# Loading the transposed input in three pieces in place of five, in a hybrid decoder layer on eight cores

**Trace summary.** The page is one execution under the profiler, slowest core; times in us unless marked ns, Lnnn a source line. Parts: engine busy times, 40 slices in busy tenths (PEclk is TensorE's granted clock), DMA queues, the critical chain, the costliest instruction groups (busy, mean ns, idle before and its releaser), DMA issues.

```text
span 145.8 us, 2880 instructions; the slowest of 8 cores (144.3 to 145.8 us)
## 1 busy us (share of the span) xinstructions
PE 137.0 (94%) x1052; PEld 123.7 (85%) x1052; DVE 87.4 (60%) x203; ACT 92.2 (63%) x214; POOL 77.9 (53%) x102
## 2 busy tenths in 40 slices
PE   7779999999999799999999999999999999999980
PEld 7667999999999589999879999998999786888740
DVE  0435994456995988999267817763487516200682
ACT  4249796999789999998179046863299257000430
POOL 2005433085963979389959972092906698500111
PEclk9999999999999999999999999999999999999997
DMA  3999999994999944765852879999600082000044
GB/s 82 222 255 305 293 362 350 319 340 132 314 256 286 296 157 146 161 192 175 250 147 55 239 151 150 262 326 352 237 7 0 0 325 109 4 0 0 0 162 162
DMA packets 9749, 27.62 MB, mean 189 GB/s; under 512 B 1604, under 2 KB 2408, under 8 KB 9736
## 3 DMA queue, kind: packets, MB, share of 16 engines
q1 hardware_dynamic: 8744, 23.25, 52.6%
q10 hardware_dynamic: 992, 4.20, 10.4%
HBM read 26.05 MB, written 1.51 MB: 189 GB/s over the span
## 4 chain that ended last, share of the span: by engine, by line
PE 42%; ACT 20%; issue 7%; DVE 7%; POOL 4%; ACTq 1%; POOLq 0%; DVEq 0%
PE pa L530 22%; PE pj L530 19%; ACT w_hi L836 5%; POOL w_lo L448 3%; ACT prob L836 2%; ACT prob L910 2%; ACT m_t L836 2%; ACT m_hi L836 2%; DVE s_sb L1238 1%; PE pa L687 1%; ACT pa L866 1%; DVE o_nat L1356 1%; DVE w_lo L1111 1%; ACT L1023 1%; DVE o_nat L1352 1%
## 5 line engine op out<-in xcount | busy, mean ns | idle before, releaser
L448 POOL TENSOR_TENSOR w_lo<-w_raw,w_hi 128x256 fp32r<-128x256 f32 x56 | 47.7, 883 | 30.0 <-ACT w_hi L836 30.0
L530 PE MATMUL pj<-h_hi,w_hi 128*128 128x260 f32 (+2 forms) x176 | 52.4, 298 | 2.2 <-DVE h_lo L1126 1.9
L530 PE MATMUL pj<-h_lo,w_hi 128*128 128x260 f32 (+2 forms) x176 | 50.7, 288 | 0.0
L530 PE MATMUL pj<-h_hi,w_lo 128*128 128x260 f32 (+2 forms) x176 | 50.6, 288 | 0.0
L530 PEld LDWEIGHTS pj<-h_hi,w_hi 128*128 128x128 f32 x176 | 33.1, 188 | 4.7 <-DVE w_lo L1111 1.5
L530 PEld LDWEIGHTS pj<-h_hi,w_lo 128*128 128x128 f32 x176 | 33.1, 188 | 0.0
L530 PEld LDWEIGHTS pj<-h_lo,w_hi 128*128 128x128 f32 x176 | 33.1, 188 | 0.0
L836 ACT ACTIVATE w_hi<-w_raw 128x1024 fp32r<-128x1024 f32 (+1 forms) x33 | 30.5, 934 | 1.8 <-DMA w_raw<-in_weights 1.6
L1111 DVE TENSOR_TENSOR w_lo<-w_raw,w_hi 128x1024 fp32r<-128x1024 f32 (+1 forms) x19 | 20.6, 1090 | 2.7 <-ACT w_hi L836 2.7
L530 PE MATMUL pa<-w_hi,y_hi 128*128 128x512 f32 x32 | 12.7, 397 | 0.0
L530 PE MATMUL pa<-w_lo,y_hi 128*128 128x512 f32 x32 | 12.5, 390 | 0.0
(11 more groups left out here) (205 smaller groups left out, 282.4 us busy)
## 6 DMA issues: line engine op xcount, KB each, us to landing
w_raw<-in_weights SPq DMA_DIRECT2D x24, 512.0 KB, 6.3
w_raw<-in_weights SPq DMA_DIRECT2D x10, 256.0 KB, 8.9
early_raw<-in_weights SPq DMA_DIRECT2D x4, 512.0 KB, 15.7
bias<-in_bias ACTq DMA_DIRECT2D x2, 768.0 KB, 7.8
late_raw<-in_weights SPq DMA_DIRECT2D x3, 512.0 KB, 6.0
x_g<-in_xt SPq DMA_DIRECT2D x3, 388.0 KB, 10.1
m_t<-in_mt SPq DMA_DIRECT2D x2, 512.0 KB, 4.2
res<-in_x_rows ACTq DMA_DIRECT2D x1, 1024.0 KB, 17.5
```

The costliest lines, as they stand in the source:

```text
L448: last = pool.tensor_tensor(w_lo[slot][:, cols], raw[:, cols], w_hi[slot][:, cols].bitcast(F32), ALU.subtract)
L530: return pe.matmul(out, lhsT, rhs, start=start, stop=stop)
```

**Timings so far.**

| | us |
|---|---|
| median of three runs | 147.85 |
| lowest of them | 147.2 |
| profiled execution, its own time | 147.59 |
| span of its slowest core (page) | 145.8 |
| spans of all cores | 144.3 to 145.8 |
| TensorE busy | 137.0 (94%) |
| ScalarE busy | 92.2 (63%) |
| VectorE busy | 87.4 (60%) |
| GpSimd busy | 77.9 (53%) |

**Computes.**

```python
h = rms_norm(x, pre_g)
cb, cc, ch, cz, q, k, v, sz, mq, mz = split(h @ w_in)          # 1024 -> 3328 columns
y_conv = cb * short_conv(cc * ch, conv_w) * silu(cz)
y_swa = sliding_window_attention(q, k, v, sinks) * silu(sz)    # window 128, ALiBi
y_mem = cross_attention(mq, mk, mv) * silu(mz)                 # 256 memory tokens
y = x + rms_norm(concat(y_conv, y_swa, y_mem) @ w_out, post_g)
```

**Change tried.** x is loaded in three pieces: block 0 alone, blocks 1 to 3, and blocks 4 to 7. The second piece takes the place of the two pieces of blocks 1 and 2 to 3 in the queue, the third that of the pieces of blocks 4 to 5 and 6 to 7. The bytes and the order in which they are asked for are the same, and so is the work of every engine.

```diff
-X_PIECES = [(0, 1), (1, 2), (2, 4), (4, 6), (6, 8)]
+X_PIECES = [(0, 1), (1, 4), (4, 8)]
...
             load_x(0)
             load_half(1, 0)
             load_x(1)
-            load_x(2)
             for n in (2, 3, 4):
                 load_half(n, 0)
             load_half(0, 1)
             load_half(1, 1)
-            load_x(3)
-            load_x(4)
+            load_x(2)
             for n in (2, 3, 4):
                 load_half(n, 1)
```

**Forecast.** The prediction took the start to be bound by loads of x and TensorE to hardly stop from Q0 on. Q0's delay of 0.8 us added to 147.6 gave 148.4 us, range 147.2 to 149.6; block 4 and the clock added nothing.

**After the run.** Change in run time: +1.2%.

The kernel with three loads is slower by about one per cent: the ratio to the kernel before is 1.012, with a 95% interval from 1.0068 to 1.0173, and when it was timed again beside another set of runs 1.0106 (1.006 to 1.0152). The kernel before took 147.5 us; the change takes 149.4 us (the median of the five executions of the change used here). Executions in which a die was disturbed, or that took over 1.5% more than the fastest of their kernel, are left out of every number in this document, among them one of the change (151.2 us) whose slowest core had a clock of 0.971. The profiled execution took 149.6 us.

What follows compares the result with a forecast made beforehand.

Steps and rivals of the forecast that it cites:

- Block 1 lands with blocks 2 and 3, near 10.4 us, so the Q weights come 0.8 us later and Q0 with them: Start of kernel: ScalarE does block 1 and its square after the merged landing, making Q weights and Q0 about 0.8 us late.
- Block 4 comes near 17.8 us, which costs TensorE nothing: Second merged load: block 4 ready by 19.1, TensorE there near 19.6; costs ScalarE about a microsecond, TensorE nothing.
- What Q0 loses has nothing behind it to vanish in: After Q0's start at 14.53 us TensorE hardly stops (busy 11.00 of 11.00 and 23.00 of 24.00 us), so the loss stays.
- The sum of 0.8 us: Whole kernel: only Q0's delay counts, 147.6 + 0.8 = 148.4 us, no change at 2% (within 2%: 0.92).
- the clock as an improbable way to 151.6 us: Gap of 2.4 us ahead of block 1 drops clock to 1.2 GHz for 18 matmuls; slower by over 2%: 0.07.

**Why the forecast had the direction right and half of the size.**

The main cause of the loss is that blocks of x wait for blocks loaded with them, at a point from which TensorE has almost no slack left. With the five loads kept as they were and only ScalarE's waits moved (block 1 waits for blocks 2 and 3, block 4 for blocks 6 and 7), the cores without a low clock took 146.06 us on average, against 145.92 us with the change and 144.95 us before. That is about 1 us. The rest of the 1.6 to 1.8 us (ratios 1.0106 and 1.012) is TensorE's clock: one core in eight had a lower mean clock (on the profiled one it fell to half in the stretch behind the gap ahead of block 1), such cores took 147.42 us, and the time is that of the slowest of eight. A core is called low here when its mean clock over the span was under 0.99, and undisturbed otherwise. V0 is the first tile on TensorE, and Q0 the first tile after the first four blocks of V0 and K0.

**Block 1 lands with blocks 2 and 3, near 10.4 us, so the Q weights come 0.8 us later and Q0 with them: Q0 came 0.8 us later, but by another path.** Over eight cores ScalarE began block 1 at 8.20 us before and at 9.36 after. TensorE began Q0 at 13.53 us before and, with the low core left out, at 14.32 after. But Q0 waited for its weights on no core after the change: it started 3.71 to 3.75 us after block 1 of V0, as soon as TensorE was through with blocks 1 to 3. The forecast had said that V0 and K0, started at about 11.7 us, would be done before Q0 could start, at about 15.3 us (14.53 + 0.8); with these 3.7 us they are done at 15.4, no earlier. ScalarE began the Q weights only 0.5 us later (10.76 and 11.22 us, the low core left out), and on core 5, from which the forecast read its times, it began them a microsecond earlier (11.87 and 10.80 us). That the size agreed is in part luck: 8.79 and 10.58 us were the times of one core, the slowest before. Over more executions the undisturbed cores lose only 0.4 us by this part, with blocks 1 to 3 merged alone (145.36 us) or with the first wait alone (145.37 us).

**Block 4 comes near 17.8 us, which costs TensorE nothing: missed.** ScalarE began block 4 at 15.28 to 18.14 us, and on three of eight cores TensorE then waited for it, 0.22 to 1.10 us. The forecast put TensorE's arrival at block 4 near 19.6 us; all cores but the one with the low clock arrive by 19.1. With blocks 4 to 7 merged alone the undisturbed cores took 145.80 us, 0.85 more than before. The two parts together cost less than their sum (0.97 against 0.41 + 0.85), since a TensorE that is late at block 1 waits less at block 4: it waited there 1.15 us on the mean of eight cores with blocks 4 to 7 merged alone, and 0.23 us with the change.

**What Q0 loses has nothing behind it to vanish in: nearly right.** From the start of V0's block 4 to the end all sixteen cores of the two traces took 126.8 to 127.0 us. Ahead of that a little does vanish: from Q0 to block 4 of V0 TensorE took 4.47 us on average before, and 4.33 us with ScalarE's first wait moved alone (block 1 waits for blocks 2 and 3), where it waited for block 4 on no core.

**The sum of 0.8 us, and the clock as an improbable way to 151.6 us: this is the term that was mis-sized.** The measured loss is about 1.8 us (1.2% of 147.5), or 1.6 us by the second timing. The forecast gave the fall of the clock to 1.2 GHz as a way to a slower kernel that would cost 3.2 us, and put none of it into the sum. By the mean clock it happened on 5 of 40 cores with the change, on 6 of 64 with the moved waits and on 3 of 248 before. One core of eight is enough: in four of five executions of the change the slowest core was a low one. On the one that was profiled, matmuls from 13.07 to 16.12 us ran at a clock of 0.50 and cost 1.6 us more up to Q0; nine matmuls of 388 columns and some of the filling, not 18. The slowest core averages 147.36 us with the change and 145.76 us before, a loss of 1.6 us; the slowest of those with an undisturbed clock average 146.54 and 145.65 us, so 0.9 us is that of the late blocks and 0.7 us that of the clock. With the gap ahead of block 1 filled by four more matmuls on a tile of ones the low cores were 1 of 80, and the time had a mean of 148.67 us in place of 149.17 (medians 148.7 and 149.4), while the undisturbed cores stayed at 146.05. So the late blocks are the larger part of the loss, and the clock 0.5 to 0.7 us of it. That split rests on averages over five and ten executions of those two kernels, whose ratios to the kernel before, 1.0106 to 1.012 and 1.0065, have intervals that overlap.

The measured time lies inside the range given, 147.2 to 149.6 us, but at its upper end, and only by the width of the range: the two terms that brought it there, the wait for block 4 and the clock, were put at nothing in the sum.

The Trainium skill ("DMA: Bandwidth & Descriptors", section "Why a DMA increments its semaphore by 16 and not by 1") says that only the full count of a load's semaphore means that all its data landed, and an intermediate one does not tell which bytes have. Here ScalarE waits for the full count of each load, and in the trace of the change it did blocks 1, 2 and 3 without an idle time between them (10.03, then 10.97 us for the next two); no run here shows what a smaller count would have told.

**What to carry to other kernels.**

A merged load makes its first piece as late as its last; where the consumer takes the pieces one by one, and stands behind the load, that delay is the price, and issues saved on a queue that is ahead of the data buy almost nothing. Here the queue had issued the load of blocks 2 and 3 by 3.0 us, and ScalarE could begin them at 10.58 (core 5 of the kernel before); the change came out 0.14 us ahead of the kernel with the same waits and five loads, which is within the scatter. On several cores read such arrivals from all of them: the starts of one block differed by up to 1.9 us within one execution, and the time is the maximum. A wait that opens a gap in TensorE early in the kernel has a second price that a mean over cores hides, since a clock that falls on one core in eight sets the time of most executions (four of five here). Whether a late operand or TensorE's own queue of work sets the next tile is read from the row of that tile: a start without a wait says that it is the work.

**What the runs showed of the hardware.**

A gap's length alone did not tell whether the clock fell. It fell around gaps of 1.91 us (with the moved waits), 2.03 us (ahead of block 0, with the four more matmuls on ones), 2.52 us (with blocks 1 to 3 merged) and 2.91 us (the change), and stayed at 1.00 behind a gap of 2.04 us ahead of block 1 on another core of the change, and behind one of 2.19 us ahead of block 4, with blocks 4 to 7 merged. The stretches behind these two gaps, on core 4 of the one and core 3 of the other, with the columns length, busy time of PE, PEld, DVE, ACT and POOL, clock, DMA share and GB/s:

```profile
10.75:14.50 3.75, 3.75 (x22) 3.75 (x23) 2.45 (x4) 3.75 (x9) 2.42 (x3) 1.00 0.98 277
```

```profile
19.55:22.00 2.45, 2.45 (x14) 2.45 (x15) 2.39 (x5) 2.45 (x7) 0.29 (x1) 1.00 1.05 386
```

With the moved waits it fell only after work had begun again: the matmul at 11.27 us still started the next one 0.17 us later, and the one at 11.73 stood 0.29 us behind the one before it.

```profile
10.98 0.45 PE L530 MATMUL pj<-h_hi,w_hi 128*128 128x388 f32 x1 [1.91 <-DVE h_lo L1130]
11.27 0.34 PE L530 MATMUL pj<-h_lo,w_hi 128*128 128x388 f32 x1
11.44 0.49 PE L530 MATMUL pj<-h_hi,w_lo 128*128 128x388 f32 x1
11.73 0.53 PE L530 MATMUL pj<-h_hi,w_hi 128*128 128x388 f32 x1
```

This is the timeline of TensorE on core 0 of that kernel; the low clock lasted until about 14.8 us. The loads of the eight cores, which run the same program on the same shapes, landed at different times: ScalarE waited for block 0 on every core and began it at 5.10 to 6.67 us in the kernel before, and with the change it waited for block 1 on every core and began it at 8.85 to 10.03 us.
